# A decoder layer's MLP: up products by a seven-product scheme, results through memory, then the down products

### What does this kernel compute?

```python
def trunk_layer(x, ...):
    ...
    mix = jnp.concatenate([o_a, o_b], axis=-1) @ w_o
    x = x + gate_m * rmsnorm(mix, g_post_mix)

    h = rmsnorm(x, g_pre_ffn) * (1 + scale_f) + shift_f
    y = jnp.square(jax.nn.relu(h @ w_up)) @ w_down
    x = x + gate_f * rmsnorm(y, g_post_ffn)
    return x, new_conv, new_ssm.astype(dt), new_k, new_v
```

### Which lines change?

The MLP becomes two passes over all prompt tokens. In the up pass, each of 32 units (two token halves by 16 groups of 256 hidden units) is a 2x2 by 2x2 block product, with blocks of 128 hidden units, 512 input channels and 512 tokens. It is formed by seven products of sums of blocks (Strassen's scheme in Winograd's form) where eight were multiplied out; each product is still three passes over four slices of channels. VectorE and GpSimd form the sums of weights and of h, VectorE and ScalarE split them, and VectorE and ScalarE combine the seven PSUM results. relu and square follow on ScalarE, and the result, 1 MB a unit, is stored to memory. In the down pass it is loaded back, split and multiplied as before, with `y` for all tokens on chip and three PSUM pairs in turn. Units 0, 15 and 16 (`EDGES`) go slice by slice, with all seven products open in seven banks. The sample tokens leave the tiles: their up and down products are plain f32 matmuls with the 32 sample columns as weights, in four column groups of the array, summed by a matmul with `pick`. The loops are written out, and h is stored channel by channel over all tokens, ahead of the store of x.

```diff
 def store(t, p):                       # output projection
+    sp.wait_ge(s_h2, t + 3)
+    sp.dma_start(h2T[:, :, bass.ds(t * P, n)], h2[0:P, p, :, 0:n]).then_inc(s_h2s[p], 16)
     sp.wait_ge(s_x1, t + 3)
     sp.dma_start(io["x1"][bass.ds(t * P, n), :], x1[0:n, p]).then_inc(s_x1s[p], 16)
-    sp.wait_ge(s_h2, t + 3)
-    sp.dma_start(h2T[bass.ds(t, 1), :, :, 0:n].rearrange("a p c t -> (a p) c t"), h2[:, p, :, 0:n]).then_inc(s_h2s[p], 16)
...
-        hhi, hlo = (m.sb(x, [P, KD, n0], FR) for x in ("h2_hi", "h2_lo"))
...
+        EDGES = (0, NG - 1, NG)
+        BANK = (0, 1, 2, 0, 3, 2, 3)
+        EDGE_BANK = (4, 5, 6, 1, 7, 2, 3)
...
+                def term(i, kk, bank, first, last, again):
+                    hi, lo = (hahi[:, i, kk], halo[:, i, kk]) if i < 2 else (hbhi[:, i - 2, kk], hblo[:, i - 2, kk])
+                    at = slice(kk * P, (kk + 1) * P)
+                    out = ps[:, bank, :]
+                    mm(out, whi[:, i, at], hi, start=first, stop=False, skip_group_check=again)
+                    mm(out, whi[:, i, at], lo, start=False, stop=False, skip_group_check=again)
+                    return mm(out, wlo[:, i, at], hi, start=False, stop=last, skip_group_check=again)
+                def sample_up(raw, j, n):
...
+                    for kk in range(KD):
+                        at = 32 * (kk % 4)
+                        last = mm(ps[at:at + 32, 7, 0:2 * P], hs[:, kk, :], up_raw(raw)[:, kk, :], start=(kk < 4), stop=(kk >= 4))
+                def sample_turn(j, n):
...
+                    for c in range(2):
+                        last = mm(ps[:, 6, c * TS:(c + 1) * TS], su[:, c * P:(c + 1) * P], k["pick"][:], start=True, stop=True)
+                def pair(n):
...
+                    for i in range(7):
...
+                        elif i == 2:
+                            pe.wait_ge(s_c12, n)
+                        elif i == 3:
+                            pe.wait_ge(s_p1, n + 1)
+                        elif i == 4:
+                            pe.wait_ge(s_c21, n)
+                        elif i == 5:
+                            pe.wait_ge(s_u4, n + 1)
+                        else:
+                            pe.wait_ge(s_c22, n + 1)
+                        for kk in range(4):
+                            last = term(i, kk, BANK[i], kk == 0 and i not in (3, 5, 6), kk == 3, i in (3, 5, 6))
+                        last.then_inc(s_pr, 1)
+                        if j and i == 1 and raw == n:
+                            sample_up(raw, j, n)
+                        if j and i == 3:
+                            sample_turn(j, n)
+                def sample_down(G):
...
+                    for c in range(2):
+                        f = 2 * G + c
+                        at = 32 * (f % 4)
+                        for h in range(2):
+                            last = mm(ps[at:at + 32, 6 + h, :], us[:, f, :], down_raw(G)[:, c, h * 512:(h + 1) * 512],
+                                      start=(f < 4), stop=(f >= 2 * NG - 4))
...
+                def h_lo(H, s):                # VectorE, per slice of channels
...
+                    v.tensor_tensor(tp[:, 3], h2[:, 1, 1], tp[:, 0], ALU.subtract).then_inc(s_tv, 1)
+                    v.tensor_tensor(tp[:, 2], h2[:, 1, 0], tp[:, 3], ALU.subtract).then_inc(s_tv, 1)
+                    minus(halo[:, 0, s], h2[:, 0, 0], hahi[:, 0, s]).then_inc(s_hl, 1)
+                    minus(hblo[:, 1:4:2, s], h2[:, 1], hbhi[:, 1:4:2, s]).then_inc(s_hl, 1)
+                    minus(halo[:, 1, s], tp[:, 3], hahi[:, 1, s]).then_inc(s_hl, 1)
+                    minus(hblo[:, 0:5:2, s], tp[:, 0:3], hbhi[:, 0:5:2, s]).then_inc(s_hl, 1)
...
+                def pair(n):                   # VectorE
+                    prep = n + 1 < NU
+                    if prep:
+                        w_sums(n + 1)
+                        w_lo(n + 1, 0)
+                    sum_01(n, 1)
+                    sum_012(n, 2)
+                    if prep:
+                        w_lo(n + 1, 1)
+                        w_lo(n + 1, 2)
...
+                    c22(n, 3)
+                    dve.wait_ge(s_pr, 7 * n + 6)
+                    add(blocks(n)[:, 1], pq[:, 1], 2).then_inc(s_c12, 1)
+                    if prep:
+                        w_lo(n + 1, 3)
...
+                    c21(n, pq[:, 1], 3)
+                    if prep:
+                        w_lo(n + 1, 4)
...
+                def sums(H, s):                # GpSimd
...
+                    g.tensor_tensor(tp[:, 0], h2[:, 0, 1], h2[:, 0, 0], ALU.subtract).then_inc(s_tp, 1)
+                    g.tensor_tensor(tp[:, 1], h2[:, 1, 1], h2[:, 0, 1], ALU.subtract).then_inc(s_tp, 1)
...
-    io["h2T"] = nc.dram_tensor("h2_scratch", (NT + 1, P, KD, P), F32, kind="Internal").ap()
+    io["h2T"] = nc.dram_tensor("h2_scratch", (P, KD, T + TS), F32, kind="Internal").ap()
+    io["u"] = nc.dram_tensor("u_scratch", (FF // P, P, 2 * D), F32, kind="Internal").ap()
```

More of the change, by code:

```diff
@@ L2485, in out_projection @@
         m.clear_sems()
[L2488 to L2526, removed]
 def mlp(nc, io, k):
@@ L2548, in mlp @@
[L2548 to L2578, removed]
+        NU = 2 * NG
@@ new lines, in mlp @@
+        HT = T // 2
+        EDGES = (0, NG - 1, NG)
+        BANK = (0, 1, 2, 0, 3, 2, 3)
+        EDGE_BANK = (4, 5, 6, 1, 7, 2, 3)
+        JOBS = {n: (n, n) for n in range(1, NG - 1)}
+        JOBS[NG + 1] = (NG, 0)
+        JOBS[NU - 1] = (NU - 1, NG - 1)
+        job_of = {raw: j + 1 for j, (raw, _) in enumerate(JOBS.values())}
+        edges = lambda n: sum(e < n for e in EDGES)
+        by_slice = lambda n: n == 0 or n - 1 in EDGES
+        wbase = [0]
+        for n in range(NU):
+            wbase.append(wbase[-1] + (16 if by_slice(n) else 5))
@@ new lines, in mlp @@
+        with ExitStack() as up_only:
+            mu = Mem(nc, up_only)
+            wsum, tp, pq = mu.sb("w_sums", [P, 4, 512]), mu.sb("h_sums", [P, 4, 512]), mu.sb("product_sums", [P, 2, 512])
+            hbhi, hblo = (mu.sb(x, [P, 5, 4, 512], FR) for x in ("h_rest_hi", "h_rest_lo"))
+        y = [m.sb(f"y_{h}", [P, KD, D]) for h in range(2)]
+        w1hi, w1lo = (m.sb(x, [P, 4, 512], FR) for x in ("w_down_odd_hi", "w_down_odd_lo"))
+        ysq = m.sb("y_squares", [P, D])
+        xb = m.sb("x_mid_in", [P, 2, D])
@@ new lines, in mlp @@
+        ysr, ysm = m.sb("y_sample_rows", [P, D]), m.sb("y_sample", [TS, D])
+        ps = m.ps("mlp_ps", [P, 8, 512])
+        s_wr = [sem(f"w_loaded_{q}") for q in range(2)]
+        s_hr = [sem(f"h2_loaded_{q}") for q in range(2)]
+        s_us = [sem(f"u_stored_{q}") for q in range(3)]
+        s_ur = [sem(f"u_loaded_{q}") for q in range(3)]
+        s_hs, s_gt, s_gr = sem("h2_sample_loaded"), sem("mlp_gate_spread"), sem("mlp_gate_read")
+        s_ws, s_wh, s_wl = sem("w_sum_step"), sem("w_hi_split"), sem("w_lo_split")
@@ new lines, in mlp @@
+        down_u = lambda G, hi: (hahi if hi else halo)[:, G % 2].rearrange("p (c b) t -> p c (b t)", c=2)
+        u_raw = lambda G: ur[:, (G + 2) % 3].rearrange("p (c t) -> p c t", c=2)
+        FINALS = [(0, t) for t in range(KD)] + [(1, t) for t in range(KD)]
+        SAMPLE = 16
+        y_rows = lambda j: ysm[:] if j == SAMPLE else y[FINALS[j][0]][:, FINALS[j][1]]
+        rows_of = lambda j: slice(0, TS) if j == SAMPLE else slice(0, P)
+        tokens_of = lambda j: slice(T, T + TS) if j == SAMPLE else slice(j * P, (j + 1) * P)
@@ L2580, in mlp @@
+        FINAL_ORDER = list(range(KD)) + [SAMPLE] + list(range(KD, 2 * KD))
+        place = {j: i for i, j in enumerate(FINAL_ORDER)}
+        on_dve = lambda j: j >= 14
+        added_by = lambda j: (s_yo, sum(on_dve(x) for x in FINAL_ORDER[:place[j] + 1])) if on_dve(j) else (
+            s_yp, sum(not on_dve(x) for x in FINAL_ORDER[:place[j] + 1]))
+        LATE = {(NG + 1, 7): [SAMPLE]}
+        for t in range(KD):
+            LATE.setdefault((NG + t // 4, 2 * (t % 4)), []).append(t)
         with nc.Block() as block:
@@ L2582, in _ @@
             def _(sp):
[L2583 to L2609, removed]
-                    else:
[L2611 to L2634, removed]
@@ L2635, in _, with load_w @@
-                for H in halves:
-                    sp.wait_ge(H.s_st, 16 * H.tiles)
+                def load_w(m_):
+                    if m_ >= 2:
+                        if m_ - 2 < NU:
+                            sp.wait_ge(s_wl, wbase[m_ - 1])
+                            if m_ - 2 in job_of:
+                                sp.wait_ge(s_sj, job_of[m_ - 2])
+                        else:
+                            sp.wait_ge(s_dl, 4 * (m_ - 2 - NU) + 4)
+                            if m_ - 2 - NU < NG:
+                                sp.wait_ge(s_sd, m_ - 2 - NU + 1)
+                    if m_ < NU:
+                        g = m_ % NG
+                        sp.dma_start(up_raw(m_), io["w_up"][:, g * 2 * P:(g + 1) * 2 * P].rearrange("(k p) f -> p k f", p=P)
+                                     ).then_inc(s_wr[m_ % 2], 16)
```

(191 more changed lines are left out.)

530 lines of the change are left out of this document (361 added, 169 removed).

### What did one profiled run look like?

One profiled execution on the slowest core, in us unless ns is written; L12 is line 12 of the kernel. 1 busy time (PEld: TensorE's weight loads), 2 busy tenths in 40 slices (PEclk: granted clock), 3 DMA queues, 4 the chain that ended last, 5 costly groups with the idle time before them and its releaser, 6 DMA issues. The chain is left out here.

```text
span 2959.6 us, 41038 instructions
## 1 busy us (share of the span) xinstructions
PE 2720.4 (92%) x16220; PEld 2314.7 (78%) x16220; DVE 1497.5 (51%) x2030; ACT 851.1 (29%) x1538; POOL 202.4 (7%) x317
## 2 busy tenths in 40 slices
PE   6999999996487897997899999999989999999996
PEld 4898989995265665886798989898967888888885
DVE  4646464636667775454444443444364444444436
ACT  3434343323054454333311112121222121121121
POOL 1001010001011111112000000000021000000001
PEclk7999999997698998998999999999989999999998
DMA  7554535446394455453310101010143011011013
GB/s 246 161 154 143 167 114 178 116 138 181 94 237 113 136 150 156 150 183 115 107 57 28 57 28 57 28 57 28 59 155 104 29 57 56 29 57 55 30 57 114
DMA packets 362453, 309.32 MB, mean 105 GB/s; under 512 B 41964, under 2 KB 311315, under 8 KB 362316
## 3 DMA queue, kind: packets, MB, share of 16 engines
q1 hardware_dynamic: 341196, 263.85, 30.4%
q10 hardware_dynamic: 15520, 24.52, 2.3%
q0 software_dynamic: 5616, 19.29, 2.0%
HBM read 235.85 MB, written 72.70 MB: 104 GB/s over the span
## 5 line engine op out<-in xcount | busy, mean ns | idle before, releaser
L2807 DVE TENSOR_TENSOR y<-y,down_ps 128x1024 f32<-128x1024 f32 (+1 forms) x272 | 332.1, 1221 | 319.0 <-PE down_ps L83 316.5
L81 PE MATMUL up_ps<-h_hi,w_up_hi 128*128 128x352 f32 (+1 forms) x1280 | 449.6, 351 | 18.0 <-DVE h_lo L2785 13.6
L81 PE MATMUL down_ps<-w_down_hi,u_hi 128*128 128x512 f32 x1088 | 439.3, 404 | 21.1 <-DVE y L2807 13.0
L83 PE MATMUL up_ps<-h_hi,w_up_lo 128*128 128x352 f32 (+1 forms) x1280 | 449.3, 351 | 0.0
L82 PE MATMUL up_ps<-h_lo,w_up_hi 128*128 128x352 f32 (+1 forms) x1280 | 448.6, 350 | 0.0
L83 PE MATMUL down_ps<-w_down_hi,u_lo 128*128 128x512 f32 x1088 | 433.3, 398 | 0.0
L82 PE MATMUL down_ps<-w_down_lo,u_hi 128*128 128x512 f32 x1088 | 431.5, 397 | 0.0
L81 PE MATMUL proj_ps<-h_hi,w_in_hi 128*128 128x262 f32 x1408 | 407.7, 290 | 9.6 <-DVE h_lo L688 8.2
L82 PE MATMUL proj_ps<-h_lo,w_in_hi 128*128 128x262 f32 x1408 | 402.7, 286 | 0.0
L83 PE MATMUL proj_ps<-h_hi,w_in_lo 128*128 128x262 f32 x1408 | 402.1, 286 | 0.0
L2797 DVE TENSOR_TENSOR relu<-relu 128x1056 f32<-128x1056 f32 (+1 forms) x64 | 79.5, 1242 | 480.1 <-ACT relu L2727 480.0
(11 more groups left out here) (495 smaller groups left out, 3610.1 us busy)
## 6 DMA issues: line engine op xcount, KB each, us to landing
w_in_raw<-in_w_in SPq DMA_DIRECT2D x88, 512.0 KB, 4.0
w_up_raw<-in_w_up SPq DMA_DIRECT2D x66, 512.0 KB, 6.8
w_down_raw<-in_w_down SPq DMA_DIRECT2D x64, 512.0 KB, 4.4
proj_scratch<-chunk_out ACTq DMA_DIRECT2D x88, 256.0 KB, 2.0
w_ada_cols<-in_w_ada SPq DMA_DIRECT2D x8, 2048.0 KB, 8.1
qkv<-proj_scratch SPq DMA_DIRECT2D x16, 768.0 KB, 6.9
p_w_ada_cols<-in_w_ada SPq DMA_DIRECT2D x4, 2048.0 KB, 14.2
prep_qk<-proj_scratch SPq DMA_DIRECT2D x16, 512.0 KB, 4.5
```

Of the source, the lines that this page charges most:

```text
L81: nc.tensor.matmul(out, whi, mhi, start=first, stop=False)
L83: return nc.tensor.matmul(out, wlo, mhi, start=False, stop=last)
L2807: v.tensor_tensor(acc, acc, pd[r, (par * H.tiles + t) % 2], ALU.add).then_inc(H.s_y, 1)
```

### How fast was the old version?

| | |
|---|---|
| measured time | 2961.69 us |
| span of the profiled execution | 2959.6 us |
| TensorE matmul (PE) busy | 2720.4 us, 92% |
| TensorE weight load (PEld) busy | 2314.7 us, 78% |
| VectorE (DVE) busy | 1497.5 us, 51% |
| ScalarE (ACT) busy | 851.1 us, 29% |
| GpSimd (POOL) busy | 202.4 us, 7% |
| up matmuls, hi by hi of 352 or 512 columns (one of three such lines) | x1280, 449.6 us |
| down matmuls, hi by hi of 512 columns (one of three such lines) | x1088, 439.3 us |
| adding down sums to `y` (DVE) | x272, 332.1 us |
| memory traffic | read 235.85 MB, written 72.70 MB |

### What happened to the run time?

Run time went down by 2.4%.

The kernel after took 2894.68 us (median of four runs, 2885.36 to 2896.42) beside 2962.46 us for the kernel before (four runs now; the first three gave the 2961.69 us above): a ratio of 0.9764, 95% interval 0.9751 to 0.9777, 68 us faster. The profiled execution spans 2894.7 us.

What follows compares the result with a forecast made beforehand. TensorE was taken to bound the MLP. Matmul time falling about 59 us, 26 us added around it and 24 us saved gave -57 us: 2905 us, range 2860 to 2938.

Steps and rivals of the forecast that it cites:

- the sum of 57: Whole kernel: matmul time down about 59 us, 26 us added around it, 24 us saved: 57 us faster.
- The trade of products: Up matmuls: seven products of 12 in place of eight save 2.8 us 32 times, about 90 us.
- The danger named beside it: Bank hand-over one product (2.8 us) late in each of 32 groups; with dear sample jobs about 2,985 us; slower 0.04.
- The samples: Sample MLP: 44 us of down tiles and about 11 of up columns go; f32 jobs add 72 to 100, say 86.
- The pitch of the matmuls that stay: MLP matmuls: no change of pitch forecast; a down tile of 12 matmuls was counted at 2.77 us.
- The transitions: Opening 12 us longer, change of token half 6, slice-by-slice product boundaries about 8; some 24 us between the halves should go.
- The change of token half: Change of token half: 6 us longer, from token sums and splits of some 5.5 us per slice on VectorE.
- the 24 us between the halves: Between the token halves: 15 us of idle and the lower clock, some 24 us, should go.
- the reload of results hides: Reload of the results: 1 MB per 22 us, claimed to hide.

### Why was the prediction right, and where its terms were not?

The forecast was 57 us faster, 2905 us in a range of 2860 to 2938; the kernel became 68 us faster, 2894.68 us (ratio 0.9764, 0.9751 to 0.9777). The main cause is the one it named. TensorE paces the MLP, and seven products of twelve matmuls in place of eight take 2.72 us off each of the 32 units of up work (256 hidden units by 1024 tokens), 87 us. With an eighth product formed again in each unit the kernel took 2975.1 us, 80 us more and 1.0045 of the kernel before (1.0026 to 1.0063): everything else in the change, taken together, makes the kernel a little slower.

But that the sum of 57 came so close to 68 is in part luck: three of its terms missed, by 27, 34 and 48 us, and not in the same direction.

- **The trade of products: forecast -90 us, right.** A steady unit takes 19.04 us and has no wait in it; with the eighth product it takes 21.76, the full 2.72 us more. The danger named beside it, banks handed over one product late in every unit, did not come: VectorE and ScalarE are done in time. (It was put at about 2985 us; the forecast's own terms, 90 us paid back and 14 us for dearer sample work on top of 2905, make it about 3009.)

- **The samples: forecast +31 us, measured +4.** What went was as forecast (55; 58 measured from groups of 48.23 and 44.58 us). What came was put at 72 to 100 us and was 62: an up job (the samples' up products of one unit) lengthens the unit by 1.77 us where 2.7 was reckoned, a down job a group by 2.12 where 1.8 to 3.5 was. The prices were taken from the prologue, and there the granted clock was 0.50 (1.2 GHz), in the steady units and groups 1.00. The row of the prologue in the kernel before, and the up products of one job in the kernel after:

```profile
30.00:50.00 20.00, 13.03 (x60) 7.56 (x52) 5.46 (x16) 4.95 (x6) 1.10 (x2) 0.50 0.31 89
1541.19 1.07 PE L2693 MATMUL mlp_ps<-w_raw,h_sample 128*32 128x256 f32 x16
```

  Sixteen records of 512 columns took 3.64 us in the prologue, so 1.82 were reckoned for 256 columns; they take 1.07 here. At half of the prologue's prices a job would be an estimated 1.35 and 0.9 to 1.75 us, less than the 1.77 and 2.12 measured. So the forecast's price missed the clock, and something that it did not count adds to the job again; what that is was not taken apart.

- **The pitch of the matmuls that stay: forecast 0, measured -34 us. A step that was missing altogether.** The sum took 2.77 us for a down tile before and after. After, the same twelve matmuls take 2.72. It is the place of the operands on chip: with the samples gone from the old kernel and its rows 1024 columns wide, a tile took 2.72 us and a group 43.80 us; with the same instructions and the rows declared 1056 wide, 2.77 and 44.62 us, and the whole kernel 2907.85 in place of 2890.95 us (one run each). That is 25 of the 34 us; that the new kernel's pitch has this cause too is inferred from its being the same 2.72. The other 9 are 0.28 us a group, which the trace of the old kernel without samples shows at the third down tile: with two PSUM pairs in turn it waits for VectorE's add of the first tile. The new kernel has three pairs and no such wait; no run tried this by itself.

- **The transitions: forecast +2 us, measured +50. The step that failed by most.** The forecast weighed 26 us of longer openings against 24 us saved between the halves. Time over the matmul time rose from 80 to 130 us. The opening grew by 15 (12 forecast). The change of token half, forecast at 6 plus part of 8, cost 33: a slice of h took 9 us of dependent work on GpSimd, VectorE and ScalarE, not 5.5, and the reads of the unit before stood behind all four slices in the engines' order, so that TensorE, its banks full, waited 19.1 us for one read. With the second half's h neither loaded, summed nor split the kernel took 2873.39 us (0.9697, 0.9669 to 0.9726) and that wait 2.0 us; 14 of the 33 us stayed. Of these 6.3 are a wait of the samples' up products, which stand ahead of a unit's own products, for VectorE's last adds of the unit before. And the 24 us between the halves did not go: they came back as 27 us in the down pass, where the first half's output tiles are loaded and stored. The forecast said that the reload of results hides; there it did not. SyncE issues transfers in order, the reload stood behind stores that waited for output tiles, and ScalarE waited 10.8 and 14.9 us for the data. With nothing moved but the reloads, a group earlier in that queue, the kernel took 2875.07 us (0.9704, 0.9688 to 0.9720), and 16 of the 27 us were gone. Spreading the output work over nine groups, which also frees the queue, gave 2875.17 us (0.9707, 0.9680 to 0.9733).

So the balance is -87 for the product, -34 for the pitch and the wait at the third tile, +4 for the samples and +52 for the transitions and a start 2 us later: -65 between the two profiled executions, -68 by the medians.

Three points stay open: which property of the addresses sets the pitch; what the rest of the 14 us is that remains at the change of half without its splits; and what moving the sample work would give. TensorE waits for it 6.3 us at the change of half, and 9.1 of the 11 us lost between the up and the down pass: there it waits for ScalarE's copy of the samples' sums, which stands in order behind the split of the first reloaded results. Both waits are read from the trace; no run moved them.

A theory that fell on the way was that VectorE, slowed by GpSimd, set the 27 us that were lost at the first half's output work. The slowing is real: a split with both inputs in SBUF took 3.03 us beside a GpSimd add of 2.40 us, and 1.22 us elsewhere, while the add of a tile, with one input in PSUM, stayed at 1.20 to 1.22 us. The Trainium skill says in "GPSIMD Engine Reference", section "1. Specifications", that GpSimd's SBUF interface is shared with VectorE and contended by VectorE instructions with two SBUF inputs. By that rule just the first kind is slowed, and the trace agrees: 3.03 against 1.21 us. But with only the reloads moved, and the slowed operations as they were, 16 of the 27 us went. Another 6 go to the samples' rows and gate, so the slowing and the lower clock of that stretch together cost some 4 us.

### What carries over to other kernels?

Where one engine was full, dropping twelve of its matmuls a unit paid all of their time in the steady state; put the effort of the estimate into the places where the stream stops, and there follow the in-order queue of each helper engine: what stands in front of the read that frees the next bank? Before crediting a rewrite, compare the pitch of instructions that it did not change; here rows of 1024 columns instead of 1056 alone were worth 25 us of steady time in the old kernel, 17 us of the whole. Before taking a price from another stage, compare the granted clock of that stage. And a transfer that the next stage needs should not stand in an in-order queue behind a store that waits for this one.

### What did the runs show of the hardware that was not expected?

- A matmul of 128x128 by 512 columns in fp32r started every 0.2267 us with operand rows of 1024 or 512 columns, and every 0.2306 to 0.2320 us with rows of 1056 columns, at a granted clock of 1.00. In the old kernel without samples the two differ in the declared row width alone.
- Matmuls with 32-column weights in plain f32, put between full ones, cost little: eight of 256 columns and two small turning ones 1.77 us together, four of 512 columns 2.12 us, at a granted clock of 1.00.
